# Two-block transformer on one core: the last and first weight chunks at six stage edges computed in two halves of the tokens

**Profiler page.** How to read it: one execution, slowest core, us unless ns; L and a number is a source line. 1 busy time by engine, 2 the same in 40 slices (tenths; PEclk the granted TensorE clock), 3 DMA queues, 4 the chain that set the end, 5 groups by cost and what they waited for, 6 DMA issues and landing times.

```text
span 2584.5 us, 37430 instructions
## 1 busy us (share of the span) xinstructions
PE 2500.0 (97%) x15408; PEld 2023.3 (78%) x15408; DVE 1105.0 (43%) x1779; ACT 1033.6 (40%) x1636; POOL 1076.8 (42%) x576
## 2 busy tenths in 40 slices
PE   7999999999999999998998999999999999999999
PEld 6888877688887788886767778888877677788887
DVE  4666232314232566602287734342025774444310
ACT  4222224525433322223544744443245365544421
POOL 3444444343544444444334244444433334344443
PEclk9999999999999999998999999999999999999999
DMA  5555443031233355533220033333333101233332
GB/s 196 193 193 183 138 157 128 33 126 36 84 102 103 115 193 192 203 111 117 74 75 17 3 98 98 98 98 92 98 119 89 50 4 66 82 98 97 92 95 92
DMA packets 78298, 273.80 MB, mean 106 GB/s; under 512 B 8752, under 2 KB 9520, under 8 KB 78000
## 3 DMA queue, kind: packets, MB, share of 16 engines
q1 hardware_dynamic: 78128, 271.40, 32.3%
HBM read 269.27 MB, written 2.10 MB: 105 GB/s over the span
## 4 chain that ended last, share of the span: by engine, by line
PE 62%; DVE 3%; ACT 1%; issue 1%; POOL 0%; DVEq 0%; POOLq 0%
PE bank L245 17%; PE bank L246 17%; PE bank L247 17%; PE bank L1691 5%; PE bank L907 1%; PE bank L1751 1%; PE bank L909 1%; PE bank L908 1%; PE bank L1547 1%; PE bank L1581 0%; PE bank L1711 0%; PE bank L330 0%; POOL w_lo L229 0%; DVE log_decay L1459 0%; DVE tmp L1470 0%
## 5 line engine op out<-in xcount | busy, mean ns | idle before, releaser
L229 POOL TENSOR_TENSOR w_lo<-raw,w_hi 128x1024 fp32r<-128x1024 f32 (+2 forms) x406 | 948.5, 2336 | 1290.0 <-PE bank L247 976.5
L245 PE MATMUL bank<-h_hi,w_hi 128*128 128x512 f32 x2112 | 836.5, 396 | 36.7 <-DVE h_lo L387 17.7
L246 PE MATMUL bank<-h_lo,w_hi 128*128 128x512 f32 x2112 | 828.2, 392 | 0.0
L247 PE MATMUL bank<-h_hi,w_lo 128*128 128x512 f32 x2112 | 827.6, 392 | 0.0
L220 ACT ACTIVATE w_hi<-raw 128x1024 fp32r<-128x1024 f32 x408 | 427.1, 1052 | 531.9 <-PE bank L247 428.7
L245 PEld LDWEIGHTS bank<-h_hi,w_hi 128*128 128x128 f32 x2112 | 399.4, 189 | 142.7 <-issue 44.2
L247 PEld LDWEIGHTS bank<-h_hi,w_lo 128*128 128x128 f32 x2112 | 400.2, 189 | 84.4
L246 PEld LDWEIGHTS bank<-h_lo,w_hi 128*128 128x128 f32 x2112 | 400.6, 190 | 80.4 <-issue 0.5
L245 PE MATMUL bank<-hidden_hi,w_hi 128*128 128x512 f32 x704 | 273.9, 389 | 0.0
L246 PE MATMUL bank<-hidden_lo,w_hi 128*128 128x512 f32 x704 | 273.9, 389 | 0.0
L247 PE MATMUL bank<-hidden_hi,w_lo 128*128 128x512 f32 x704 | 273.9, 389 | 0.0
(11 more groups left out here) (427 smaller groups left out, 2691.2 us busy)
## 6 DMA issues: line engine op xcount, KB each, us to landing
ada<-in_ada SPq DMA_DIRECT2D x96, 512.0 KB, 3.8
raw<-in_ff_up SPq DMA_DIRECT2D x88, 512.0 KB, 6.0
raw<-in_l.ff_up SPq DMA_DIRECT2D x88, 512.0 KB, 3.6
raw<-in_l_fm SPq DMA_DIRECT2D x36, 512.0 KB, 3.6
raw<-in_ff_down SPq DMA_DIRECT2D x32, 512.0 KB, 4.6
raw<-in_l.ff_down SPq DMA_DIRECT2D x32, 512.0 KB, 3.6
raw<-in_l_wo SPq DMA_DIRECT2D x16, 512.0 KB, 3.6
raw<-in_ff_down SPq DMA_DIRECT2D x16, 384.0 KB, 3.1
```

The source lines that it names most:

```text
L229: pool.tensor_tensor(self.wlo[lo][:, 0:kt * P], self.raw[slot][:, 0:kt * P], self.whi[slot][:, 0:kt * P].bitcast(F32), ALU.subtract).then_ ...
L245: pe.matmul(bank[:, :], wh[:, b], hi[:, k, :], start=first, stop=False)
L246: pe.matmul(bank[:, :], wh[:, b], lo[:, k, :], start=False, stop=False)
L247: return pe.matmul(bank[:, :], wl[:, b], hi[:, k, :], start=False, stop=last)
```

**Starting point.**

| edge | sums of squares start, us | first product of the next stage, us | between, us |
|---|---|---|---|
| feed-forward 1 to attention, first block | 378.87 | 387.90 | 9.03 |
| attention to feed-forward 2, first block | 829.79 | 839.25 | 9.46 |
| first block to second block (two norms) | 1207.60 | 1231.73 | 24.13 |
| mixers to feed-forward, layer 0 | 1532.01 | 1539.80 | 7.79 |
| layer 0 to layer 1 | 1901.61 | 1911.35 | 9.74 |
| mixers to feed-forward, layer 1 | 2211.65 | 2219.43 | 7.78 |

**Reference program.**

```python
def _rmsnorm(x, g):
    xf = x.astype(jnp.float32)
    y = xf * lax.rsqrt(jnp.mean(xf * xf, axis=-1, keepdims=True) + NORM_EPS)
    return (y * g.astype(jnp.float32)).astype(x.dtype)
...
        f = _swiglu(_rmsnorm(x, ffn1_pre_g[l]), ffn1_w_gate[l], ffn1_w_up[l], ffn1_w_down[l])
        x = x + 0.5 * _rmsnorm(f, ffn1_post_g[l])
        h = _rmsnorm(x, mix_pre_g[l])
        proj = h @ w_in[l]
...
        x = x + _rmsnorm(merged @ w_out[l], mix_post_g[l])
        f = _swiglu(_rmsnorm(x, ffn2_pre_g[l]), ffn2_w_gate[l], ffn2_w_up[l], ffn2_w_down[l])
        x = x + 0.5 * _rmsnorm(f, ffn2_post_g[l])
...
        h = _rms_norm(x, norm1_g[l]) * (1.0 + sc1) + sh1
        pa, pb, pc, pd = _split(h @ w_in[l], GROUP_COLS)
...
        x = x + g1 * (y @ w_out[l])
        h = _rms_norm(x, norm2_g[l]) * (1.0 + sc2) + sh2
        x = x + g2 * _conv_glu_ffn(h, ffn_up[l], ffn_conv[l], ffn_conv_b[l], ffn_down[l])
```

**Modification.** At the six edges the tokens are cut into halves A and B. The last two chunks of a stage are multiplied for half A, half A, half B, half B (a feed-forward stage has its last output tile, three chunks, cut this way), and the first two chunks of the next stage for A and then B, with products of 256 tokens. Squares of the tiles that are ready earlier are taken and added on ScalarE and VectorE while the stage still runs; the sum, root, reciprocal and spreading are done once for each half, and so are the rows. The third chunk of a stage takes the products with `w_lo` last. At the edge between the blocks half A and half B of the two norms are interleaved. The layer's modulation vectors are made ahead of the edge. Cut to its core, with blank lines left out (the edges not shown are built in the same way):

```diff
+    def pe_half(self, pe, s, i, j, bank, hi, lo, cut, h, layer=0, first=True, last=True, name=None, amid={}):
+        if h == 0:
+            pe.wait_ge(self.lo_made, s.number(i, j, layer) + (PRIME + 1))
+        kt = s.chunks[j][3]
+        for k in range(kt):
+            if k in amid:
+                amid[k]()
+            ins = self.pe_tile_half(pe, s, j, k, bank, hi, lo, cut, h, first and k == 0, last and k == kt - 1)
+        if h:
+            ins.then_inc(self.chunk_done, 1)
+        elif name is not None:
+            ins.then_inc(*self.m.mark("pe", name))
+    def pe_tile_half(self, pe, s, j, k, bank, hi, lo, cut, h, first, last):
+        wh, wl = self.whi[(s.first + j) % RAW], self.wlo[(s.first + j) % LO]
+        b, out = slice(k * P, k * P + P), cut(bank[:, :], h)
+        pe.matmul(out, wh[:, b], cut(hi[:, k, :], h), start=first, stop=False)
+        pe.matmul(out, wh[:, b], cut(lo[:, k, :], h), start=False, stop=False)
+        return pe.matmul(out, wl[:, b], cut(hi[:, k, :], h), start=False, stop=last)
+    def pe_two_half(self, pe, s, banks, hi, lo, h, layer, tiles, lag=3, amid={}):
+        for k in range(KD + lag):
+            if k in amid:
+                amid[k]()
+            if k < KD:
+                if k == 0:
+                    pe.wait_ge(self.lo_made, s.number(0, 0, layer) + (PRIME + 1))
+                pe.wait_ge(*self.m.done(tiles(k, h)))
+                ins = self.pe_tile_half(pe, s, 0, k, banks[0], hi, lo, part, h, k == 0, k == KD - 1)
+                if h and k == KD - 1:
+                    ins.then_inc(self.chunk_done, 1)
+            if k >= lag:
+                if k == lag:
+                    pe.wait_ge(self.lo_made, s.number(0, 1, layer) + (PRIME + 1))
+                ins = self.pe_tile_half(pe, s, 1, k - lag, banks[1], hi, lo, part, h, k == lag, k == KD + lag - 1)
+        if h:
+            ins.then_inc(self.chunk_done, 1)
+    def pe_low_last(self, pe, s, i, j, bank, hi, lo, layer=0):
+        wh, wl = self.whi[(s.first + j) % RAW], self.wlo[(s.first + j) % LO]
+        pe.wait_ge(self.hi_made, s.number(i, j, layer) + (PRIME + 1))
+        for k in range(KD):
+            b = slice(k * P, k * P + P)
+            pe.matmul(bank[:, :], wh[:, b], hi[:, k, :], start=k == 0, stop=False)
+            pe.matmul(bank[:, :], wh[:, b], lo[:, k, :], start=False, stop=False)
+        pe.wait_ge(self.lo_made, s.number(i, j, layer) + (PRIME + 1))
+        for k in range(KD):
+            ins = pe.matmul(bank[:, :], wl[:, k * P:k * P + P], hi[:, k, :], start=False, stop=k == KD - 1)
+        ins.then_inc(self.chunk_done, 1)
...
+class HalfNorm:
+    def __init__(self, mc, nm, whole, sq=None, layer=None):
+        self.mc, self.m, self.nm, self.whole, self.layer = mc, mc.m, nm, whole, layer
+        self.sq = mc.sq if sq is None else sq
+    def rows(self, h):
+        return slice(HD * h, HD * h + HD)
+    def mark(self, sem, name):
+        with self.m.layer(self.layer), self.m.outside():
+            return self.m.mark(sem, f"{self.nm}.{name}")
+    def wait(self, eng, name):
+        with self.m.layer(self.layer), self.m.outside():
+            eng.wait_ge(*self.m.done(f"{self.nm}.{name}"))
+    def table_act(self, act):
+        act.activation(self.mc.tmp[2][:, 0:1], self.mc.eps, ACT.Sqrt).then_inc(*self.mark("act", "table"))
+    def square_act(self, act, k, src):
+        act.activation(self.sq[:, k, :], src, ACT.Square).then_inc(*self.mark("act", f"sq{k}"))
+    def square_half_act(self, act, k, h, src):
+        act.activation(part(self.sq[:, k, :], h), part(src, h), ACT.Square).then_inc(*self.mark("act", f"sq{k}.{h}"))
+    def add_dve(self, dve, k):
+        if k == 1:
+            self.wait(dve, "sq0")
+        else:
+            dve.wait_ge(*self.m.mine("dve"))
+        self.wait(dve, f"sq{k}")
+        total = self.sq[:, 0, :]
+        dve.tensor_tensor(total, total, self.sq[:, k, :], ALU.add).then_inc(*self.mark("dve", "total"))
+    def sums_pe(self, pe, h):
+        mc = self.mc
+        tiles = ([0] if self.whole else []) + list(range(self.whole, KD))
+        for k in tiles:
+            self.wait(pe, "total" if k < self.whole else f"sq{k}.{h}")
+            for q in (2 * h, 2 * h + 1):
+                x = pe.matmul(mc.bank[7][32 * q:32 * q + 32, 0:P], mc.ones[:, 0:32], by_time(self.sq[:, k, :], q),
+                              start=k == tiles[0], stop=k == tiles[-1])
+        x.then_inc(*self.mark("pe", f"sum.{h}"))
+    def std_act(self, act, h):
+        mc, r = self.mc, self.rows(h)
+        self.wait(act, f"sum.{h}")
+        act.activation(mc.tmp[2][r, 0:P], mc.bank[7][r, 0:P], ACT.Sqrt, bias=mc.eps[r, :], scale=1.0 / D).then_inc(*self.mark("act", f"std.{h}"))
+    def invert_dve(self, dve, h):
+        mc, r = self.mc, self.rows(h)
+        self.wait(dve, f"std.{h}")
+        dve.reciprocal(mc.tmp[3][r, 0:P], mc.tmp[2][r, 0:P]).then_inc(*self.mark("dve", f"rows.{h}"))
+    def spread_pe(self, pe, h):
+        mc, r = self.mc, self.rows(h)
+        self.wait(pe, f"rows.{h}")
+        for q in (2 * h, 2 * h + 1):
+            row = mc.ident[r, 32 * q:32 * q + 1].to_broadcast([HD, P])
+            x = pe.matmul(by_time(self.factors(h), q), row, mc.tmp[3][r, 0:P], start=True, stop=True)
+        x.then_inc(*self.mark("pe", f"rstd.{h}"))
+    def factors(self, h):
+        return self.mc.bank[6 - h]
...
+class PostNorm(HalfNorm):
+    def dve(self, dve, gain, half, early, between, late):
+        mc, m, nm = self.mc, self.m, self.nm
+        def tiles(h):
+            self.wait(dve, f"rstd.{h}")
+            for k in range(KD + 1):
+                if k < KD:
+                    dve.scalar_tensor_tensor(part(mc.tmp[4 + k % 4][:, :], h), part(mc.f[:, k, :], h), gain(k), part(self.factors(h)[:, :], h),
+                                             ALU.mult, ALU.mult).then_inc(*self.mark("dve", f"t{k}.{h}"))
+                if k:
+                    self.wait(dve, f"t{k - 1}.{h}")
+                    xs = rows_of(mc.x[:, k - 1, :], h)
+                    dve.scalar_tensor_tensor(xs, packed(mc.tmp[4 + (k - 1) % 4][:, :], h), half, xs, ALU.mult, ALU.add).then_inc(*self.mark("dve", f"x{k - 1}.{h}"))
+                if h == 0 and k == 2:
+                    late()
+                if h == 0 and k == 4:
+                    self.invert_dve(dve, 1)
+        early()
+        self.invert_dve(dve, 0)
+        between()
+        tiles(0)
+        tiles(1)
+        dve.wait_ge(*m.mine("dve"))
...
+class ShiftNorm(HalfNorm):
+    def tile_dve(self, dve, k, h):
+        mc = self.mc
+        if k >= 4:
+            self.wait(dve, f"h{k - 4}.{h}")
+        dve.tensor_tensor(part(mc.tmp[4 + k % 4][:, :], h), part(mc.x[:, k, :], h), part(self.factors(h)[:, :], h), ALU.mult).then_inc(*self.mark("dve", f"v{k}.{h}"))
+    def lo_half(self, eng, mine, k, h):
+        mc = self.mc
+        self.wait(eng, f"u{k}.{h}")
+        eng.tensor_tensor(part(mc.hl[:, k, :], h), part(mc.tmp[4 + k % 4][:, :], h), part(mc.hh[:, k, :], h).bitcast(F32), ALU.subtract).then_inc(
+            *self.mark(mine, f"h{k}.{h}"))
+    def last_dve(self, dve):
+        self.wait(dve, "rstd.1")
         for k in range(KD + 2):
             if k < KD:
+                self.tile_dve(dve, k, 1)
+            if k >= 2 and k % 2 == 0:
+                self.lo_half(dve, "dve", k - 2, 1)
+    def dve(self, dve, late):
+        self.wait(dve, "rstd.0")
+        for k in range(KD + 2):
+            if k < KD:
+                self.tile_dve(dve, k, 0)
             if k >= 2:
+                self.lo_half(dve, "dve", k - 2, 0)
+            if k == 1:
+                late()
+            if k == 3:
+                self.invert_dve(dve, 1)
+        self.last_dve(dve)
+    def last_pool(self, pool):
+        for k in range(1, KD, 2):
+            self.lo_half(pool, "pool", k, 1)
+    def rows_act(self, act, k, h, gain, shift):
+        mc = self.mc
+        t = part(mc.tmp[4 + k % 4][:, :], h)
+        self.wait(act, f"v{k}.{h}")
+        act.activation(part(mc.hh[:, k, :], h), t, ACT.Identity, scale=gain(k), bias=shift(k)).then_inc(*self.mark("act", f"hh{k}.{h}"))
+        act.activation(t, t, ACT.Identity, scale=gain(k), bias=shift(k)).then_inc(*self.mark("act", f"u{k}.{h}"))
+    def act(self, act, gain, shift, late, weights):
         for k in range(KD):
+            self.rows_act(act, k, 0, gain, shift)
+            if k == 1:
+                late()
+            if k == 2:
+                self.std_act(act, 1)
+        weights()
         for k in range(KD):
+            self.rows_act(act, k, 1, gain, shift)
...
+            elif j == 0:
+                banks = [self.bank(0), self.bank(1)]
+                self.mc.pe_two_half(pe, s, banks, self.hi, self.lo, 0, layer, self.tiles, amid=self.between(pe))
+                self.mc.pe_two_half(pe, s, banks, self.hi, self.lo, 1, layer, self.tiles)
+            elif j == 2:
+                self.mc.pe_low_last(pe, s, 0, j, self.bank(j), self.hi, self.lo, layer)
```

(191 more changed lines are left out.)

469 lines of the change are left out of this document (310 added, 159 removed).

**Predicted.** TensorE bounds the kernel, waiting at six edges (67.9 us). Gains of 3 to 4 us per second-block feed-forward edge, 4 to 6 for other single norms and 2 to 4 between blocks sum to about 23: 2561 us, range 2546 to 2575.

**Outcome.** Change in run time: +0.57%.

With the change the kernel took 2601.03 us (median of 4 runs, 2595.1 to 2601.89) beside 2584.57 us before: 1.0057 times as long, 95% interval 1.0045 to 1.007. It is slower by about 15 us where about 23 us of gain were forecast.

A forecast was written before the change was run, and what follows sets the result against it.

The forecast's parts named there:

- The norm of half A: At the edges, products of half B take 5 to 6 us, the chain to the first half row 6 to 7; nearly one norm hidden.
- half products: On TensorE at the edges, half products cost 0.24 us a pair where a whole one takes 0.227, about 1.2 us an edge.
- the time of the first two chunks: After an edge, 16 half rows at 0.85 us take 13.6 us where 8 tiles took 11.3; they, not TensorE, set the end.
- The other three edges with one norm: Single-norm edges other than those into a feed-forward of the second block: a net gain of 4 to 6 us each.
- Between the blocks: Second norm and its rows still follow the first half by half; a gain of 2 to 4 us of the edge's 24.1.
- The other side, as it was named: Strided half rows on VectorE and GpSimd cost 1.5 us: 24 us of rows an edge, about 2605 us; slower given 0.05.

**Why the prediction was wrong.**

**What was right.** The norm of half A does go under the products of half B: at the edge into the feed-forward of layer 0 TensorE waited 2.92 us for the first row where the whole stretch from the sums to the first product had been 7.8 us. Over the six edges the first product of the next stage came 2.4 to 6.8 us sooner. At the full clock half products cost what was reckoned: 0.12 us each.

**The step that failed: the time of the first two chunks.** The prediction let 16 half rows of 0.85 us, 13.6 us, set the end of the first two chunks, and took nothing else to stand in their way. The rows did set the end, but ScalarE needed 21.5 us from its first half row to its last at the edge into the feed-forward of layer 0, where eight whole rows had taken 11.4. So there the two chunks took 19.9 us from their first product, where they had taken 13.4, and 2.4 us won at the front became 4.0 us lost. At the same edge of layer 1 it was 19.9 for 13.4 us again, at a granted clock of 0.77 instead of 0.91, so the clock did not set it. This loss is the largest part of the slower time: with just the two edges into the feed-forward put back as they were, the kernel fell from 1.0057 to 1.0032 of the kernel before, some 6.5 of the 15 us. It has three main parts in one chain; some 1.7 us more are other work of ScalarE between the rows:

- *The pace.* A half row takes ScalarE 0.98 us (two activations, 0.49 each from start to start), and a whole one 1.41. Sixteen take 15.7 us, not 13.6, and 4.4 us more than eight whole ones.
- *The other norm in the same queues.* At the edges into the feed-forward and from layer to layer the root of half B's norm stands in ScalarE's queue after three rows of half A and waits for TensorE's sums, which stand behind TensorE's first tile. ScalarE stood 3.3, 1.9 and 3.4 us there. Of the 3.3 us all but 0.8 went when GpSimd's instruction of the next point was cut into four. The prediction had priced half B's norm as work (half of a sum, root and reciprocal) and not as a stop.
- *GpSimd, moved into the way.* Before, GpSimd made the second chunk's `w_lo` while the norm was still computed, and had ended (1534.61 us) when VectorE began the rows (1536.69). With the norm hidden, it runs while the first rows are made, and VectorE's first subtraction takes 2.01 us instead of 0.41; with the `w_lo` in four pieces it took 0.42 again. The Trainium skill, page "SBUF — State Buffer", section "Who interferes with whom", says that a VectorE instruction with two inputs in SBUF contends with a GpSimd instruction that reads SBUF, and that the second to issue blocks until the first is done. The trace agrees, with 2.01 us for the subtraction and 0.41 for the VectorE product beside it that has an input in PSUM.

**No one of the three is the cause alone.** Half B's norm later in the queues gave 1.0039 of the kernel before, `w_lo` in four pieces 1.0037, both 1.0021; with ScalarE's second activation left out, and nothing else, 1.0027. The intervals of the first two (1.0025 to 1.0053, 1.0024 to 1.005) overlap that of the changed kernel (1.0045 to 1.007), and it is the traces that show their waits gone. Only with all three did the time fall below that of before, to 0.9971 (0.9961 to 0.9981). That kernel leaves out an activation that the kernel before has in its whole rows, so it is no better version of it, and the kernel before was not run without that activation: how much of the 0.9971 is the halving's is not shown. It does show that these three took what the earlier start had won: at the edge into the feed-forward of layer 0 the two chunks took 15.2 us instead of 19.9, and the edge cost 2.3 us less than before the change. With ScalarE's second activation left out alone, TensorE was the next limit: busy 13.98 of 14 us with its half products, 5 of them at the half clock (0.51).

**The other three edges with one norm.** A gain of 4 to 6 us was forecast for each and was not there: the edge from feed-forward 1 to attention came out at +1.1 us, that from attention to feed-forward 2 at -1.6, that from layer 0 to layer 1 at +0.8. (The prediction's own terms sum to 20 to 30 us, not to 19 to 30; that changes nothing here.) At the last the same waits show: VectorE's first subtraction took 2.01 us and ScalarE stood 1.9 us. At the first, 1.5 us of gain still stood when the third chunk began; later TensorE waited 0.95 us for a `w_lo`, and the products right after 16 tiny ones (2.82 us) ran at 0.43 us each instead of 0.23 for 3 us, at the half clock (0.51). Why the clock fell there and not before the change was not tried.

**Between the blocks.** A gain of 2 to 4 us was forecast, a loss of 4.0 measured. There the root of half B's norm stood behind all eight rows of half A, and its sums behind thirteen of TensorE's half tiles, which ran at the half clock (0.50) up to 1231 us; ScalarE waited 4.36 us for the sums, then 1.16 us more for the spreading. With half B's sums moved forward, behind seven half tiles, the two waits were 2.72 and 1.97 us, 0.8 less together, and the edge cost 3.3 us, 0.7 less. So the waits are passed on to the edge, but no run took them away, and how much of the 4.0 us they are stays open.

**The other side, as it was named.** The prediction's way to be slower was half rows of 1.5 us and a time of 2605 us. The time was near that, but by chance, for the way was another: VectorE's half steps cost 0.41 us and GpSimd's 0.73, ScalarE's pace was 0.98 us, and the waits in the queues made up the rest.

**What stays open.** About 4.3 us of the 15 lie in the token projections of both layers, where the granted clock fell in the profiled execution and not before. It came and went between the kernels tried, so no cause is claimed. What halving alone is worth with rows that cost no more in halves is open too.

**What to carry to other kernels.**

Time won by hiding one stage can be lost again in the stage that uses its result. Before cutting an edge in two, price the half instruction on every engine of the chain (here 0.49 us on ScalarE against 0.71 for a whole one) and ask which engine has the longest queue of them; here that was ScalarE, and it set the end. Put the second half's small serial steps behind the first half's bulk work in every in-order queue: here they stopped it for up to 3.4 us, though moving them alone gained only some 4.7 us in all. And see what other engines used the old idle gap for: here GpSimd's `w_lo` came to run where the first rows are made.

**What the runs showed of the hardware.**

A single GpSimd instruction of 1024 columns (2.35 us) delayed a VectorE subtraction of 256 columns from 0.41 to 2.01 us. Cut into four of 256 columns it took 3.18 us altogether, or 2.82 where no such subtraction ran beside it, and the same subtraction took 0.42. A VectorE instruction that read one operand from PSUM took its 0.41 us beside the running GpSimd instruction.
